# First pair's mean squares from its rows, loaded ahead of the second pair's transposed tokens; first loads through two queues, 16 idle products, gates in one step

**Profile.** The page is one execution under the profiler, slowest core; times in us unless marked ns, Lnnn a source line. Parts: engine busy times, 40 slices in busy tenths (PEclk is TensorE's granted clock), DMA queues, the critical chain, the costliest instruction groups (busy, mean ns, idle before and its releaser), DMA issues.

```text
span 510.0 us, 6404 instructions; the slowest of 8 cores (508.6 to 510.0 us)
## 1 busy us (share of the span) xinstructions
PE 499.5 (98%) x2376; PEld 415.0 (81%) x2376; DVE 338.7 (66%) x566; ACT 285.8 (56%) x470; POOL 23.8 (5%) x24
## 2 busy tenths in 40 slices
PE   8999999999999999999999999999999999999994
PEld 7787878888888888888888888888888888888884
DVE  4888888696969584674544685858556666554554
ACT  5778763737473762344445665755556556544642
POOL 1001120202020200000000000000000000000001
PEclk9999999999999999999999999999999999999999
DMA  8964013231043102263353467666666666777762
GB/s 252 327 231 166 0 60 106 62 104 64 21 146 81 31 22 62 60 159 112 105 144 84 123 179 218 180 193 177 190 185 187 183 183 188 181 183 194 193 161 84
DMA packets 32927, 71.16 MB, mean 140 GB/s; under 512 B 3488, under 2 KB 3744, under 8 KB 32000
## 3 DMA queue, kind: packets, MB, share of 16 engines
q1 hardware_dynamic: 32752, 70.48, 48.0%
q10 hardware_dynamic: 144, 0.26, 0.1%
HBM read 69.68 MB, written 1.05 MB: 139 GB/s over the span
## 4 chain that ended last, share of the span: by engine, by line
PE 91%; DVE 4%; DMA 2%; ACT 1%; issue 1%; POOL 0%; DVEq 0%; ACTq 0%; POOLq 0%
PE ps L586 16%; PE ps L587 16%; PE ps L590 16%; PE ps L394 10%; PE ps L396 10%; PE ps L395 10%; DMA xT_raw<-xT 2%; PE ps L517 2%; PE ps L414 1%; PE ps L407 1%; PE ps L720 1%; PE ps L452 1%; DVE xT_lo L1143 1%; PE ps L431 1%; PE ps L607 1%
## 5 line engine op out<-in xcount | busy, mean ns | idle before, releaser
L1286 DVE SCALAR_TENSOR_TENSOR ring_lo<-ring_raw,first_in,ring_hi 128x512 fp32r<-128x512 f32 x144 | 101.0, 748 | 26.8 <-ACT ring_hi L864 26.1
L864 ACT ACTIVATE ring_hi<-ring_raw,first_in 128x512 fp32r<-128x512 f32 x144 | 96.5, 721 | 36.0 <-DMA ring_raw<-w_vr 10.6
L586 PE MATMUL ps<-ring_hi,hT_hi 128*128 128x512 f32 x176 | 69.6, 395 | 0.0
L587 PE MATMUL ps<-ring_hi,hT_lo 128*128 128x512 f32 x176 | 68.6, 390 | 0.0
L590 PE MATMUL ps<-ring_lo,hT_hi 128*128 128x512 f32 x176 | 54.3, 390 | 0.0
L394 PE MATMUL ps<-key_hi,x_hi 128*128 128x512 f32 x112 | 44.9, 401 | 1.0 <-POOL key_lo L1124 0.8
L1143 DVE TENSOR_TENSOR ring_lo<-ring_raw,ring_hi 128x512 fp32r<-128x512 f32 x44 | 29.5, 691 | 22.7 <-ACT ring_hi L760 22.4
L396 PE MATMUL ps<-wk_hi,xT_lo 128*128 128x512 f32 x112 | 43.8, 391 | 0.0
L394 PE MATMUL ps<-wk_hi,xT_hi 128*128 128x512 f32 x112 | 43.8, 391 | 0.0
L395 PE MATMUL ps<-wk_lo,xT_hi 128*128 128x512 f32 x112 | 43.8, 391 | 0.0
L395 PE MATMUL ps<-key_lo,x_hi 128*128 128x512 f32 x112 | 43.8, 391 | 0.0
(11 more groups left out here) (205 smaller groups left out, 925.0 us busy)
## 6 DMA issues: line engine op xcount, KB each, us to landing
ring_raw<-w_gu SPq DMA_DIRECT2D x88, 256.0 KB, 3.2
ring_raw<-w_down SPq DMA_DIRECT2D x44, 256.0 KB, 3.6
x_stage<-x SPq DMA_DIRECT2D x8, 1024.0 KB, 11.7
ring_raw<-w_vr SPq DMA_DIRECT2D x32, 256.0 KB, 2.8
xT_raw<-xT SPq DMA_DIRECT2D x7, 1024.0 KB, 6.7
ring_raw<-w_out SPq DMA_DIRECT2D x16, 256.0 KB, 3.3
wk_raw<-w_qk SPq DMA_DIRECT2D x4, 512.0 KB, 9.3
ring_raw<-w_qk SPq DMA_DIRECT2D x8, 256.0 KB, 3.0
```

Source lines behind the costliest of these rows:

```text
L586: pe.matmul(ps[:, banks[t], :], l_hi[:, k, tok(t)], w_hi, start=first, stop=False)
L587: pe.matmul(ps[:, banks[t], :], l_lo[:, k, tok(t)], w_hi, start=False, stop=False)
L864: act.activation(ring_hi[slot][:, :], ring_raw[slot][:, :], ACT.Copy, scale=by)\
L1286: dve.scalar_tensor_tensor(out=ring_lo[slot][:, :], in0=ring_raw[slot][:, :], scalar=by, in1=ring_hi[slot][:, :].bitcast(F32), op0=ALU.mul ...
```

**Old kernel.**

- time, median of 3 runs: 512.36 us (512.0 to 512.46)
- the profiled execution: its own time: 512.0 us
- its span, slowest core (7): 510.0 us
- spans of the eight cores: 508.6 to 510.0 us
- mean granted TensorE clock: 0.996 to 0.998
- TensorE busy: 499.5 us (98%)
- VectorE busy: 338.7 us (66%)
- ScalarE busy: 285.8 us (56%)
- GpSimd busy: 23.8 us (5%)

**Task.**

```python
def rmsnorm(x, g):
    xf = x.astype(jnp.float32)
    y = xf * lax.rsqrt(jnp.mean(xf * xf, axis=-1, keepdims=True) + EPS)
    return (y * g.astype(jnp.float32)).astype(x.dtype)

def gla_mixer(h, w_in, w_a2, b_a, norm_g, w_out):
    proj = h @ w_in
    q, k, v, r, a_low = jnp.split(proj, [qk, 2 * qk, 2 * qk + vd, 2 * qk + 2 * vd], axis=-1)
    log_a = jax.nn.log_sigmoid((a_low @ w_a2 + b_a).astype(f32)) / GLA_TAU
    ...
    lc = jnp.cumsum(chunks(log_a, GLA_DK), axis=2)
    lend = lc[:, :, -1:]
    ...
    d_state = jnp.einsum('bcshd,bcshv->bchdv', k * jnp.exp(lend - lc), v)

    def step(s, inp):
        g, ds = inp
        return g[..., None] * s + ds, s
```

**Patch.**

1. Pair 0's mean squares come from its rows, as those of the other pairs do: ScalarE squares each tile of rows with a running sum. The squares of the transposed tokens, VectorE's additions and TensorE's product with ones go. The rows of pair 0 are loaded ahead of the transposed tokens of pair 1, where they were loaded behind the rows of pair 1.
2. The second half of pair 0's transposed tokens and two of the four parts of the key weights are issued by ScalarE, ahead of its table load, the rest by SyncE as before.
3. 16 idle products instead of 28.
4. `min(gate, 0) - softlog` is one VectorE instruction instead of two, for all pairs.
5. The order of a few VectorE and ScalarE steps around pair 0 follows from this.

```diff
--- before.py
+++ after.py
@@ -47,7 +47,7 @@
 NGU = HID // 256
 KH = HID // P
 RING = 8
-WARMING = 28
+WARMING = 16
 APART = 6
 
 
@@ -152,7 +152,7 @@
         junk = sb("junk", region(2 * KB), [P, D], BF16)
         ident = const[:, 4, :]
 
-        ones, xT_squares = key_lo[0][:, 0, :], sb("xT_squares", GATES, [P, KD, OWN])
+        ones = key_lo[0][:, 0, :]
         after, upto, border, carried = (tri[:, n, :] for n in range(4))
         total_row = sb("total_row", RINGS + 28 * KB, [1, QK])
 
@@ -174,15 +174,14 @@
         init, wa_ready, wa2_ready, tri_ready, ones_ready = (
             sem(n) for n in ("init", "wa_ready", "wa2_ready", "tri_ready", "ones_ready"))
         wk_hi_done, wk_lo_done = sem("wk_hi_done"), sem("wk_lo_done")
-        xT_squared, squares_added, first_summed = sem("xT_squared"), sem("squares_added"), sem("first_summed")
         xT_hi_done, xT_lo_done, x_hi_done, x_lo_done, x_squared = (
             sem(n) for n in ("xT_hi_done", "xT_lo_done", "x_hi_done", "x_lo_done", "x_squared"))
         root_steps, rstd_ready = sem("root_steps"), sem("rstd_ready")
         variance_done, root_log, root_guess = sem("variance_done"), sem("root_log"), sem("root_guess")
         a_done, aT_hi_done, aT_done, z_done, z_ready = (
             sem(n) for n in ("a_done", "aT_hi_done", "aT_done", "z_done", "z_ready"))
-        z_abs, z_min, z_exp, z_log, gate_done, gate_hi_done, gate_lo_done = (
-            sem(n) for n in ("z_abs", "z_min", "z_exp", "z_log", "gate_done", "gate_hi_done", "gate_lo_done"))
+        z_abs, z_exp, z_log, gate_done, gate_hi_done, gate_lo_done = (
+            sem(n) for n in ("z_abs", "z_exp", "z_log", "gate_done", "gate_hi_done", "gate_lo_done"))
         r_done, r_summed, decayed = sem("r_done"), sem("r_summed"), sem("decayed")
         total_done, row_hi_done, row_lo_done = sem("total_done"), sem("row_hi_done"), sem("row_lo_done")
         k_done, key_done, key_hi_done, key_lo_done = (
@@ -323,12 +322,6 @@
             def load_xT(p):
                 if p >= 2:
                     sp.wait_ge(k_done, 2 * (p - 1))
-                if p == 0:
-                    for part, loaded in ((slice(0, KD // 2), xT_first), (slice(KD // 2, KD), xT_loaded[0])):
-                        sp.dma_start(xT_raw_of(p)[:, part, :], xT[0, :, part, :]).then_inc(loaded, 16)
-                        if loaded is xT_first:
-                            sp.dma_start(first_in[:, :], first_small).then_inc(first_loaded, 16)
-                    return
                 sp.dma_start(xT_raw_of(p)[:, :, :], xT[p]).then_inc(xT_loaded[p % 2], 16)
 
             def load_x(p):
@@ -345,17 +338,17 @@
             def load_keys(k):
                 sp.dma_start(wk_raw[:, k:k + 2, :], w_qk[:, k:k + 2, QK:]).then_inc(wk_loaded[k // 2], 16)
 
-            load_xT(0)
+            part = slice(0, KD // 2)
+            sp.dma_start(xT_first_raw[:, part, :], xT[0, :, part, :]).then_inc(xT_first, 16)
+            sp.dma_start(first_in[:, :], first_small).then_inc(first_loaded, 16)
             load_keys(0)
             sp.dma_start(wa2_raw[:, :], w_a2).then_inc(wa2_loaded, 16)
-            load_keys(2)
             load_keys(4)
-            load_keys(6)
+            load_x(0)
             sp.dma_start(b_gate[:, :], gate_bias).then_inc(bias_loaded, 16)
             load_xT(1)
             sp.dma_start(const_in[:, :], const_small).then_inc(const_loaded, 16)
             load_x(1)
-            load_x(0)
             load_x(2)
             for p in range(PAIRS):
                 if p + 2 <= PAIRS:
@@ -431,15 +424,6 @@
                     pe.matmul(ps[:, BANKS_Z[i], :], aT[:, tok(i)], wa2_parts[:, :], start=True, stop=True)\
                         .then_inc(z_done, 1)
 
-            def first_sums():
-
-                pe.wait_ge(squares_added, 3)
-                for i in range(NT):
-                    for k in range(2):
-                        ins = pe.matmul(ps[:, BANK_R, 2 * i:2 * i + 2], xT_squares[:, k, tok(i)], ones[:, 0:2].bitcast(F32),
-                                        start=k == 0, stop=k == 1)
-                ins.then_inc(first_summed, 1)
-
             def key_rows(p, i, k):
                 return three(ps[:, bank_of_key(p, i), :], xT_hi[p % 2][:, k, tok(i)], xT_lo[p % 2][:, k, tok(i)],
                              wk_hi[:, k, :], wk_lo[:, k, :], k == 0, k == KD - 1)
@@ -520,8 +504,6 @@
                 first_keys(k)
                 if k == 2:
                     gates(0)
-                if k == 4:
-                    first_sums()
             low_rank(1)
             keys(1, 0, 0, 4)
             gates(1)
@@ -770,16 +752,12 @@
                     act.wait_ge(xT_loaded[p % 2], 16 * (p // 2 + 1))
                 hi(xT_hi[p % 2][:, k, :], xT_raw_of(p)[:, k, :]).then_inc(xT_hi_done, 1)
 
-            def first_squares(n):
-                act.activation(xT_squares[:, 4 * n:4 * n + 4, :], xT_first_raw[:, 4 * n:4 * n + 4, :], ACT.Square)\
-                    .then_inc(xT_squared, 1)
-
             def squares(p, tiles=range(NT)):
                 act.wait_ge(x_loaded[p], 16)
                 for i in tiles:
                     n = 2 * p + i
-                    if n > NT:
-                        act.wait_ge(x_squared, n - NT)
+                    if n > 0:
+                        act.wait_ge(x_squared, n)
                     act.activation(junk[:, :], stage_of(p)[:, i, :], ACT.Square, accum_out=sumsq[:, n:n + 1])\
                         .then_inc(x_squared, 1)
 
@@ -870,18 +848,21 @@
                     act.activation(wk_hi[:, k, :], wk_raw[:, k, :], ACT.Copy, scale=gain[:, 0, k:k + 1])\
                         .then_inc(wk_hi_done, 1)
 
+            part = slice(KD // 2, KD)
+            act.dma_start(xT_first_raw[:, part, :], xT[0, :, part, :]).then_inc(xT_loaded[0], 16)
+            for k in (2, 6):
+                act.dma_start(wk_raw[:, k:k + 2, :], w_qk[:, k:k + 2, QK:]).then_inc(wk_loaded[k // 2], 16)
             act.preload_act_table_set("natural_log_exp_and_others")
             turned_hi(0, 0)
             turned_hi(0, 1)
             act.wait_ge(first_loaded, 16)
-            first_squares(0)
             first_weights_hi(0, 2)
             rank_hi(0)
             first_weights_hi(2, 3)
-            first_squares(1)
             first_weights_hi(3, KD)
+            squares(0)
+            guess_root(0)
             turned_hi(1, 0)
-            guess_root(0)
             turned_hi(1, 1)
             soft_log(0, 0)
             soft_log(0, 1)
@@ -1010,7 +991,7 @@
                     if n > 0:
                         act.wait_ge(o_squared, n)
                     else:
-                        act.wait_ge(x_squared, 2 * PAIRS)
+                        act.wait_ge(x_squared, 2 * PAIRS + 2)
                     act.activation(junk[:, 0:DV], ps[:, BANKS_O[t][hd // 2], (hd % 2) * DV:(hd % 2 + 1) * DV], ACT.Square,
                                    accum_out=o_sumsq[:, n:n + 1]).then_inc(o_squared, 1)
             unit_parts(R + KD + 4, OUT + 4)
@@ -1193,13 +1174,9 @@
 
             def variances(p):
                 cols = slice(2 * p, 2 * p + 2)
-                if p == 0:
-                    dve.wait_ge(first_summed, 1)
-                    sums = ps[:, BANK_R, 0:4].rearrange("p (i n) -> p i n", n=2)[:, :, 0]
-                else:
-                    dve.wait_ge(x_squared, 2 * p)
-                    sums = sumsq[:, cols]
-                dve.tensor_scalar(variance[:, cols], sums, 1 / D, EPS, ALU.mult, ALU.add).then_inc(variance_done, 1)
+                dve.wait_ge(x_squared, 2 * p + 2)
+                dve.tensor_scalar(variance[:, cols], sumsq[:, cols], 1 / D, EPS, ALU.mult, ALU.add)\
+                    .then_inc(variance_done, 1)
 
             def roots(p):
                 cols = slice(2 * p, 2 * p + 2)
@@ -1224,18 +1201,12 @@
                 dve.scalar_tensor_tensor(out=gate[:, i, :], in0=ps[:, BANKS_Z[i], :], scalar=rstd[:, n:n + 1],
                                          in1=b_gate[:, :], op0=ALU.mult, op1=ALU.add).then_inc(z_ready, 1)
 
-            def gates_min(p, i=0):
+            def gates_of(p, i=0):
+
                 part = gates_part(p, i)
-                dve.wait_ge(z_abs, gates_parts(p, i))
-                dve.tensor_scalar(gate[:, part, :], gate[:, part, :], 0.0, None, ALU.min).then_inc(z_min, 1)
-
-            def gates_of(p, i=0):
-
-                part = gates_part(p, i)
-                dve.wait_ge(z_min, gates_parts(p, i))
                 dve.wait_ge(z_log, gates_parts(p, i))
-                dve.tensor_tensor(gate[:, part, :], gate[:, part, :], softlog[:, part, :], ALU.subtract)\
-                    .then_inc(gate_done, 1)
+                dve.scalar_tensor_tensor(out=gate[:, part, :], in0=gate[:, part, :], scalar=0.0,
+                                         in1=softlog[:, part, :], op0=ALU.min, op1=ALU.subtract).then_inc(gate_done, 1)
 
             def gates_lo(p, i=0):
                 part = gates_part(p, i)
@@ -1294,10 +1265,6 @@
```

(20 more changed lines are left out.)

**After the run.** About level: a run takes 0.21% more time than it did.

| | before | after |
|---|---|---|
| time, median of 21 runs each | 512.16 us (511.85 to 512.63) | 513.18 us (512.24 to 514.18) |
| ratio | 1 | 1.0021, 95% interval 1.0015 to 1.0026 |
| profiled execution: its time, slowest span | 512.0, 510.0 us (core 7) | 512.72, 510.6 us (core 4) |
| mean span of the eight cores | 509.25 us | 509.91 us |
| TensorE busy | 499.5 us | 496.4 us |

The change makes the kernel 1.0 us slower. TensorE and VectorE have less to do; the time went into waits.

The account below looks back on a forecast made before the run. TensorE sets the end, by what releases it before 66 us. Landing 0.3 us, less GpSimd contention 0.2 us, and waits of 0.24 and 0.26 us sum to about 1.0 us gained: 511.3 us, range 509.6 to 512.8.

Parts of the forecast that it names:

- the third pair's tokens pin the first outer product: At 41.15 us: TensorE waits for a key part chained to tokens landing at 35.09, so most of 2.2 us is lost.
- 2.2 us early: TensorE's early start: 1.2 us from fewer idle products plus the sums of squares (0.95 us), mostly lost at 41.15 us.
- the second queue recovers 0.3 us: At the start: the second queue brings the landing of the third pair's transposed tokens an estimated 0.3 us earlier.
- 16 idle products start the real work 1.2 us earlier: TensorE's start: up to 3.7 us saved, counted as 1.2 because ScalarE splits the second token half from 8.25 to 9.3.
- the sums of squares leave TensorE: Before the first outer product: TensorE no longer makes the sums of squares, 0.95 us less.
- the one-step gates take away the wait at 44 us: TensorE's wait of 0.24 us at 44.44 hangs on VectorE, where the minimum at 41.57 goes; counted as gained.
- a share of 0.2 us: VectorE's minimum took 1.12 us at 37.71 against 0.41 at 41.57; less contention with GpSimd gains 0.2 us.
- The 0.26 us near 52 us: TensorE's wait of 0.26 us at 52.42 hangs on VectorE, where the minimum goes; counted as gained.
- the 0.90 us near 65 us: TensorE's wait of 0.90 us at 65.53 follows ScalarE's logarithm and stays.
- The strongest way to be wrong: Pair 0's rows delay the second pair's tokens, gates come 2 us late, TensorE passes 41.15: about 513.6 us; chance 0.14.

Follow-up runs that it names:

- the load order alone: The kernel before with only the load of pair 0's rows (1 MB) moved ahead of pair 1's transposed tokens: 517.35 us, ratio 1.0089 (1.0076 to 1.0102).

**Why the prediction was wrong.**

The prediction was 511.3 us, faster by 1.0 us; the kernel took 513.18, slower by 1.0 us. The main cause: loading the rows of pair 0, the first pair (1 MB), ahead of the second pair's transposed tokens brings the latter 2.8 us later (split at 22.8 instead of 19.95 us, mean of the cores), ScalarE begins the gates of pair 0 behind them, 1.5 us later (24.7 instead of 23.2), and VectorE's fixed order carries that on to the keys of the first outer product, which starts at 41.4 instead of 40.7 us. The late tokens also hold TensorE directly: its 16 low-rank products with them take 3.07 instead of 2.16 us. From the second pair's first product to the first outer product TensorE takes 17.05 us, where it took 15.59. The rows part alone, put into the kernel before, made it 1.0032 (1.0021 to 1.0043) times as long, about 1.6 us. Smaller causes add to it, and the one-step gates give 0.13% back.

The causes overlap, and no single part, taken out of the change, shows its own price. With the rows taken out the kernel took 1.0018 (1.0009 to 1.0026) of the time before. There the stretch was back at 15.47 us, but the key weights were late and the granted clock fell on six of eight cores; the mean core was back within 0.1 us, the slowest core stood 1.68 us above the mean instead of 0.80. With all first loads put back into one queue it took 1.0021 (1.0012 to 1.0030), the same as the kernel after, and with 28 idle products 1.0008 (0.9998 to 1.0017). So that the rows are the main cause rests on the rows put in alone and on that stretch, not on their removal.

**That the third pair's tokens pin the first outer product and so nothing early matters: wrong, the step that failed.** It was read from one core. Before the change core 7, the slowest, was the only one of eight that waited at its first outer product (0.80 us, released by the key part behind tokens that landed at 35.09). On the seven others the trace shows no wait of TensorE between 25.2 and 43.0 us, so any delay ahead of it went straight to the end. The landing itself was forecast well (these tokens are split at 34.22 us before and at 34.19 after, mean of the cores), and yet the outer product came 0.7 us later: what releases it now, on the six of eight cores that wait there (0.17 to 0.44 us), is the chain behind VectorE's step for the second tile's keys, at 38.95 us on the slowest core, which is late because the gates were late. Nor did TensorE arrive 2.2 us early, as counted: at the second pair's first product it was 0.8 us ahead (24.35 instead of 25.12), and it lost 1.5 us from there to the first outer product.

**That the second queue recovers 0.3 us: wrong sign.** It does move more in the first 9.7 us (217 against 199 GB/s, mean of the cores, after against before), and then less (313 against 328 from 9.7 to 24.2 us). But those needed first came later: the first tokens were split at 7.3 instead of 6.6 us and the first key weights at 12.0 instead of 10.7. The two queues alone made the kernel before 1.0014 (1.0005 to 1.0023) times as long, 0.7 us; in the kernel after, their removal changed nothing that could be measured. The Trainium skill, "DMA: Bandwidth & Descriptors", section "Issuing engines are not separate DMA queues", says that starting transfers on several engines at once only saves the time that it takes to start them. The trace agrees: in the kernel before with only the two queues added, SyncE issued the second pair's tokens on core 4 at 4.59 us instead of 6.31, and they were split no sooner (20.1 against 19.95 us, mean of the cores).

**That 16 idle products start the real work 1.2 us earlier: half of it, and at a price that was not counted.** The first real product came 0.6 us earlier (9.4 against 10.0), but the first key product 0.9 us later (12.9 against 12.0), as its weights were late. And TensorE now stands idle for 2.1 us between the idle products and the real ones. On some cores the granted clock then falls to its lower level of 1.2 GHz for part of the stretch from 8 to 20 us (0.76 from 8 to 12 us and 0.82 from 12 to 16 us on core 3 of the profiled execution, after a wait of 2.94 us; its first eight low-rank products took 2.02 us, where core 4 took 1.18). It does not always fall: core 1 waited 2.99 us and kept the full clock. A core's mean clock was under 0.9945 in 50 of 168 core executions of the kernel after and in none of 400 of the kernel before. Where the rows are taken out of the change, the cores with such a dip have a span 1.4 us longer than the others; with the rows the difference is less: a mean span of 510.16 us between 0.991 and 0.9945 and 510.61 below, against 509.96 above. With 28 products put back the kernel took 1.0008 (0.9998 to 1.0017) of the time before. The Trainium skill, "TensorE: Matmul & The Clock Gate", section "HAM oscillation — how this bites in real kernels", tells how waits for data between matmuls let the clock fall so that the next ones run at half rate. Core 3 agrees; core 1 shows that a wait of this length need not do it.

**That the sums of squares leave TensorE: right.** From the first key product to the second pair's first product TensorE took 11.5 instead of 13.1 us. Of these 1.6 us, 0.95 are the sums' products, as counted, and 0.4 the wait for the last key weight, which is gone.

**That the one-step gates take away the wait at 44 us: right, and more than was counted.** It was on all eight cores before and is on none after; the part alone gained 0.13% (ratio 0.9987, 0.9978 to 0.9996), 0.7 us, where 0.24 us and a share of 0.2 us were counted. The 0.26 us near 52 us, counted as gained, stayed (0.25 to 0.29), and so did, as forecast, the 0.90 us near 65 us.

**The strongest way to be wrong was named, and given too little.** Second tokens at 22.6 us and late gates, 513.6 us: measured 22.8 us and 513.18. The mechanism was part of what happened, with gates 1.5 instead of 2 us late; that the total came so close is luck, as the queues and the idle products cost too and the one-step gates gave back. Its chance of 0.14 rested on the single core's slack.

**The sum by the trace.** The mean span of the eight cores grew by 0.66 us: 0.26 us up to the end of the last early wait (65.01 to 65.27), 0.40 us behind it (444.24 to 444.64). The former, mean of the cores, is: the first real product comes 0.59 us earlier; from it to the first key product 1.45 us more; from there to the second pair's first product 1.63 less; from there to the first outer product 1.46 more; from there to the last early wait 0.43 less. In the latter, three of the eight cores (0, 2 and 7) wait 0.33, 0.80 and 0.50 us at the first product of the output projection, and none before. That is 0.20 us in the mean; no wait of TensorE over 0.15 us stands for the other 0.20 us. On core 2 ScalarE shows what for: a weight that lands late.

```profile
290.60 1.38 ACT L842 ACTIVATE ring_hi<-ring_raw,first_in 128x512 fp32r<-128x512 f32 x2 [2.97 <-DMA ring_raw<-w_out]
291.89 1.06 ACT L742 ACTIVATE oT_hi<-ps 128x512 fp32r<-128x512 f32 x2
```

```profile
293.85 0.50 PE L568 MATMUL ps<-ring_hi,oT_hi 128*128 128x512 f32 x1 [0.80 <-DVE oT_lo L1124]
```

The rest of the 1.0 us is spread: the slowest core stood 1.17 us above the mean of the cores in the 21 executions of the kernel after and 0.80 us in 29 executions of the kernel before.

**What stays open.** The parts don't add up: alone they give +0.32% (rows), +0.14% (queues) and -0.13% (gates), the 16 products about +0.13%, together 0.46% against 0.21% measured. That two delays which hold up the same engines overlap would explain it, but no run isolates it. The price of 16 products comes from taking them out; they were not put into the kernel before alone. Why the output projection waits is open too: cores with a wait of over 0.3 us there were seen only where 16 products are: on three cores of eight in the kernel after, one without the rows, five with one queue. With 28 products put back one core waited 0.17 us, and with single parts put into the kernel before none did. There is one profile of each.

**What to carry to other kernels.**

Read slack on every core, not on the slowest: where the slowest one alone waits for a transfer, the seven others show whether that point absorbs a delay. Ahead of a load put only what is needed earlier than it, and follow what stands behind it in each engine's fixed order; one line moved cost 4.5 us here. Change the idle products at the start only together with the arrival of the first data, since the gap that they leave can cost the clock. Put a part in alone and also take it out: here the two gave different prices.

**What the runs showed of the hardware.**

- With the first loads issued through two queues alone, the rate of the first 9.7 us was 218 instead of 199 GB/s and afterwards, up to 24.2 us, 311 instead of 328 (mean of eight cores), and what was issued first came later: the first 512 KB were split 0.8 us later.
- Gaps of TensorE of 1.69 and 1.27 us, with eight plus eight low-rank products between them, were followed by a stretch at half clock on one core of the kernel without the rows; on another (core 5) 1.68 and 1.42 us were not. In the kernel after, a gap of 2.94 us was followed by such a stretch on core 3, one of 2.99 us on core 1 was not. A gap of 3.7 us in the kernel with the load order alone was followed by 0.50 from 28 to 32 us.
- VectorE's 128x512 subtraction took 1.78 us (37.24 us, core 4 after) where it met GpSimd's subtraction, and 0.69 us where it did not (36.19 us, core 7 before), on the path of the first outer product.
